# The opening by row block, the rotary embedding by transfers within SBUF, and three smaller edits in a two-block transformer kernel

## The diff under test

The opening loads xT and slot 0 in quarters, and PE runs the first four chunks side by side in four banks, row block by row block. All rotation products leave PE. In their place GpSimd (POOL) issues transfers within SBUF that copy the partner rows of a chunk to one of three buffers (four transfers a chunk, two where the width is 32); DVE multiplies the buffer by sines that hold the sign, the chunk by the cosines, and adds. Each pair's sums are first inverted as 128x8 and then copied out 64 times. The loads of the second block's w_in wait for earlier uses of their slots, and those of its w_out also for the read of y. Constants for the rotation matrices go.

```diff
-PROJ1 = [("qk", 0)]
-for _c in range(1, 8):
-    PROJ1 += [("qk", _c), ("rot", _c - 1)]
-PROJ1 += [("v", 0), ("rot", 7)] + [("v", t) for t in range(1, T)]
+PROJ1 = [("qk", c) for c in range(8)] + [("v", t) for t in range(T)]
 PROJ1 += [("u", c) for c in range(4)] + [("gate", t) for t in range(T)]
 PROJ1_ACT = ("qk", "u", "gate")
 
-PROJ2 = [("cq", 0), ("cq", 1), ("ckv", 0), ("kr", 0), ("ssq", 0), ("na", 0), ("ssq", 1), ("krrot", 0), ("na", 1)]
-PROJ2 += [("uq", h) for h in range(MLA_H)] + [("na", 2)] + [("uqrot", h) for h in range(MLA_H)]
-PROJ2 += [("na", 3)] + [("uk", c) for c in range(MLA_H // 2)] + [("swa", 0)] + [("uv", t) for t in range(T)]
-PROJ2 += [("swa", 1), ("swarot", 0), ("swa", 2), ("swarot", 1), ("swa", 3), ("swarot", 2), ("va", 0), ("swarot", 3)]
-PROJ2 += [("va", t) for t in range(1, T)]
+PROJ2 = [("cq", 0), ("cq", 1), ("ckv", 0), ("kr", 0), ("ssq", 0), ("na", 0), ("ssq", 1), ("na", 1)]
+PROJ2 += [("uq", h) for h in range(MLA_H)] + [("na", 2), ("na", 3)] + [("uk", c) for c in range(MLA_H // 2)]
+PROJ2 += [("uv", t) for t in range(T)] + [("swa", c) for c in range(4)] + [("va", t) for t in range(T)]
 PROJ2_ACT = ("cq", "ckv", "kr", "na", "ssq", "uq", "uv", "swa")
+
+
+ROPES2 = [("kr", 0)] + [("uq", h) for h in range(MLA_H)] + [("swa", c) for c in range(4)]
+
+
+def rows_moved(w):
+    return [(HD * h + n * s, HD * h + n * (1 - s), n) for h in range(2) for s in range(2)
+            for n in [8 if w == "qk" else HD // 2]] if w in ("qk", "swa") else [
+        (HD, HD + MLA_ROPE // 2, MLA_ROPE // 2), (HD + MLA_ROPE // 2, HD, MLA_ROPE // 2)]
+
+
+BUFFER = {"qk": (0, 1, 2, 0, 1, 2, 0, 1), "kr": (0, 1, 2, 0, 1, 0, 1, 2, 0, 1, 2)}
...
+        moved = [probs[:, 1024:1536], probs[:, 1536:2048], probs[:, 0:512]]
...
-            for half in range(2):
-                ks = slice(4 * half, 4 * half + 4)
-                sp.dma_start(xT[:, ks], a["xT"].rearrange("(k p) s -> p k s", p=P)[:, ks]).then_inc(x_in[half].sem, 16)
-                sp.dma_start(slot[0][:, ks], w_in1[:, ks, 0:512]).then_inc(x_in[half].sem, 16)
+            for q in range(4):
+                ks = slice(2 * q, 2 * q + 2)
+                sp.dma_start(xT[:, ks], a["xT"].rearrange("(k p) s -> p k s", p=P)[:, ks]).then_inc(x_in[q].sem, 16)
+                sp.dma_start(slot[0][:, ks], w_in1[:, ks, 0:512]).then_inc(x_in[q].sem, 16)
...
-            for s, w, (c0, n) in [(i, w_in2, c) for i, c in enumerate(IN2)] + [(4, w_out2, (0, 512)),
-                                                                               (5, w_out2, (512, 512))]:
+            def free1(s):
+
                 if SET1_OF[s] == "gu":
-                    sp.wait_ge(ex1["gu"].sem, ex1["gu"].at(n_rounds * (RUNS1 * 2)))
+                    sp.wait_ge(ex1["gu"].sem, ex1["gu"].at(extra * (RUNS1 * 2) + (RUNS1 * 2 - (s in (1, 2)))))
                 else:
-                    sp.wait_ge(ex1["dn"].sem, ex1["dn"].at(n_rounds * (RUNS1 * 4)))
-                load2(s, w, 0, c0, n)
+                    sp.wait_ge(ex1["dn"].sem, ex1["dn"].at(extra * (RUNS1 * 4) + (RUNS1 * 4 - 2 * (s == 3))))
+
+            extra = sp.value_load(rounds_i[0:1, 1:2], min_val=0, max_val=S // C - 1)
+            for s in (1, 2, 3, 0):
+                free1(s)
+                c0, n = IN2[s]
+                load2(s, w_in2, 0, c0, n)
+            for t in range(T):
+                sp.wait_ge(y_in[t].sem, y_in[t].at(16))
+            for s in (4, 5):
+                free1(s)
+                load2(s, w_out2, 0, 512 * (s - 4))
...
+            for b in range(3):
+                pool.memset(moved[b], 0.0).then_inc(moved_clear.sem, 1)
+            pool.wait_ge(moved_clear.sem, 3)
+            for c in range(8):
+                pool.wait_ge(took1_a.sem, nth(PROJ1, PROJ1_ACT, PROJ1.index(("qk", c))))
+                if c >= 3:
+                    pool.wait_ge(qk1_ready.sem, c - 2)
+                for to, src, n in rows_moved("qk"):
+                    pool.dma_start(moved[c % 3][to:to + n, :], qk1[src:src + n, c, :]).then_inc(moved_in[c % 3], 16)
...
+                def move(r):
+
+                    w, i = ROPES2[r]
+                    x = {"kr": kr_raw, "uq": qk2[:, 8 + i, :], "swa": qk2[:, 4 + i, :]}[w]
+                    pool.wait_ge(took2_a.sem, took2_a.at(nth(PROJ2, PROJ2_ACT, PROJ2.index((w, i))), l))
+                    pool.nop(nofuse=True)
+                    if r >= 2:
+                        pool.wait_ge(rope2.sem, rope2.at(max([1] + [q + 1 for q in range(r) if of2[q] == of2[r]]), l))
+                        pool.nop(nofuse=True)
+                    for to, src, n in rows_moved(w):
+                        pool.dma_start(moved[of2[r]][to:to + n, :], x[src:src + n, :]).then_inc(moved_in[of2[r]], 16)
+
+                for r in range(1 + MLA_H):
+                    move(r)
...
+            for k in range(K):
+                if k % 2 == 0:
+                    pe.wait_ge(x_in[k // 2].sem, 32)
+                for i in range(4):
+                    mm = pe.matmul(bank[i][:, :], slot[0][:, k, i * P:(i + 1) * P], xT[:, k, :], start=(k == 0),
+                                   stop=(k == K - 1))
+                    if k == K - 1:
+                        mm.then_inc(proj1.sem, 1)
             for n, (w, i) in enumerate(PROJ1):
+                if n < 4:
+                    continue
...
-                elif w == "rot":
-                    pe.wait_ge(first_in.sem, 16)
-                    pe.wait_ge(took1_a.sem, nth(PROJ1, PROJ1_ACT, PROJ1.index(("qk", i))))
-                    mm = product(b, [(tab(FIRST_AT, "rot"), qk1[:, i, :])])
...
-                    elif w == "krrot":
-                        pe.wait_ge(took2_a.sem, took2_a.at(nth(PROJ2, PROJ2_ACT, PROJ2.index(("kr", 0))), l))
-                        pe.nop(nofuse=True)
-                        mm = product(b[HD:MLA_D, :], [(tab(SECOND_AT, "rot_mla")[HD:MLA_D, :], kr_raw[HD:MLA_D, :])])
...
-                    elif w == "uqrot":
-                        pe.wait_ge(took2_a.sem, took2_a.at(nth(PROJ2, PROJ2_ACT, PROJ2.index(("uq", i))), l))
-                        pe.nop(nofuse=True)
-                        mm = product(b[HD:MLA_D, :], [(tab(SECOND_AT, "rot_mla")[0:MLA_D, :], qk2[0:MLA_D, 8 + i, :])])
...
-                        v.reciprocal(rb.rearrange("p (t j x) -> p t j x", t=T, j=2),
-                                     spread(sums.rearrange("p (j t) -> p t j", j=2), 3, HD))\
+                        v.reciprocal(sums, sums).then_inc(chain.sem, 1)
+                        v.wait_ge(chain.sem, chain.next())
+                        v.tensor_copy(rb.rearrange("p (t j x) -> p t j x", t=T, j=2),
+                                      spread(sums.rearrange("p (j t) -> p t j", j=2), 3, HD))\
                          .then_inc(sg["inverse"].sem, 1)
...
+                x, m = qk1[:, c, :], moved[c % 3]
+                v.wait_ge(moved1[c % 3].sem, moved1[c % 3].at(moved_by(qk_plan, c)))
+                v.tensor_tensor(m, m, sin1, ALU.mult).then_inc(c1.sem, 1)
+                v.tensor_tensor(x, x, cos1, ALU.mult).then_inc(c1.sem, 1)
+                c1.next()
+                v.wait_ge(c1.sem, c1.next())
+                v.tensor_tensor(x, x, m, ALU.add).then_inc(qk1_ready.sem, 1)
+                v.wait_ge(qk1_ready.sem, c + 1)
             for n, (w, i) in enumerate(PROJ1):
                 if w in PROJ1_ACT:
                     continue
                 v.wait_ge(proj1.sem, n + 1)
-                b = bank[n % 8][:, :]
-                if w == "v":
-                    v.tensor_copy(v1[:, i, :], b).then_inc(took1_v.sem, 1)
-                else:
-                    v.tensor_tensor(rot_tmp, b, sin1, ALU.mult).then_inc(took1_v.sem, 1)
-                    v.tensor_tensor(qk1[:, i, :], qk1[:, i, :], cos1, ALU.mult).then_inc(c1.sem, 1)
-                    v.wait_ge(c1.sem, c1.next())
-                    v.wait_ge(took1_v.sem, nth(PROJ1, PROJ1_ACT, n))
-                    v.tensor_tensor(qk1[:, i, :], qk1[:, i, :], rot_tmp, ALU.add).then_inc(qk1_ready.sem, 1)
-                    v.wait_ge(qk1_ready.sem, i + 1)
+                v.tensor_copy(v1[:, i, :], bank[n % 8][:, :]).then_inc(took1_v.sem, 1)
...
+                def rope(r):
+
+                    w, i = ROPES2[r]
+                    part = slice(0, P) if w == "swa" else slice(HD, MLA_D)
+                    x = {"kr": kr_raw, "uq": qk2[:, 8 + i, :], "swa": qk2[:, 4 + i, :]}[w][part, :]
+                    dst = kr_new[part, :] if w == "kr" else x
+                    cos, sin = (tab(SECOND_AT, n + ("" if w == "swa" else "_mla"))[part, :] for n in ("cos", "sin"))
+                    m = moved[of2[r]][part, :]
+                    v.wait_ge(moved2[of2[r]].sem, moved2[of2[r]].at(moved_by(ROPES2, r), l))
+                    v.tensor_tensor(m, m, sin, ALU.mult)
+                    v.tensor_tensor(dst, x, cos, ALU.mult).then_inc(c.sem, 1)
                     v.wait_ge(c.sem, c.next())
-                    v.wait_ge(took2_v.sem, took2_v.at(nth(PROJ2, PROJ2_ACT, n), l))
```

(76 more changed lines are left out.)

22 lines of the change are left out of this document (6 added, 16 removed).

## What the kernel has to compute

```python
def first_block(...):                       # DEPTH = 1
    for layer in range(DEPTH):
        proj = h @ w_in[layer]              # 1024 -> 2560: q, k, v, u, gate
        q = apply_partial_rope(q, cos, sin) # the first 16 of a head's 64 columns
        k = apply_partial_rope(k, cos, sin)
        attn_out = dilated_mixture_attention(q, k, v)
        sgu_out = spatial_gating(u, vs, ...)
        mix = jnp.concatenate([attn_out, sgu_out], -1) @ w_out[layer]
        h = layer_norm(DEEPNORM_ALPHA * h + mix, ...)
        moe = hierarchical_moe(h, ...)      # top-1 group, top-2 experts
        h = layer_norm(DEEPNORM_ALPHA * h + moe, ...)

def apply_partial_rope(t, cos, sin):
    t1, t2 = t[..., :half], t[..., half:ROT_DIM]
    return jnp.concatenate([t1 * cos - t2 * sin, t2 * cos + t1 * sin, t[..., ROT_DIM:]], -1)

def apply_rope(x, cos, sin):                # second block: window and latent heads
    x1, x2 = jnp.split(x, 2, axis=-1)
    return jnp.concatenate([x1 * c - x2 * s, x2 * c + x1 * s], axis=-1)
```

## Baseline

| what | value |
|---|---|
| median of 3 runs | 2306.4 us (2303.84 to 2311.92) |
| profiled execution, its own time | 2313.13 us |
| its span in the trace | 2311.4 us |
| PE busy | 2053.1 us (89%) |
| DVE, ACT, POOL busy | 673.4 us (29%), 409.7 us (18%), 180.1 us (8%) |
| mean granted clock of PE | 0.952 |
| chain that ended last | PE 52%, issue 25%, DMA 15%, DVE 7%, ACT 1% |

### Profiler output for the unedited kernel

One profiled execution on the slowest core, in us unless ns is written; L12 is line 12 of the kernel. 1 busy time (PEld: TensorE's weight loads), 2 busy tenths in 40 slices (PEclk: granted clock), 3 DMA queues, 4 the chain that ended last, 5 costly groups with the idle time before them and its releaser, 6 DMA issues.

```text
span 2311.4 us, 23964 instructions
## 1 busy us (share of the span) xinstructions
PE 2053.1 (89%) x8824; PEld 946.0 (41%) x8824; DVE 673.4 (29%) x1218; ACT 409.7 (18%) x846; POOL 180.1 (8%) x193
## 2 busy tenths in 40 slices
PE   7997968878199989699999999799989699999996
PEld 3444434333134544354444443335544344444442
DVE  2115431110523574501111111242773311111112
ACT  0023011111111451101111111211551111111111
POOL 3004001110000033000000000000240000000000
PEclk9998979999599989899999999899999799999998
DMA  9022049997711110269999999511010399999995
GB/s 346 1 78 107 30 189 425 424 423 306 300 54 73 37 33 2 97 284 427 429 428 429 428 429 425 210 73 73 8 26 32 135 427 430 428 429 428 429 428 246
DMA packets 69457, 578.19 MB, mean 250 GB/s; under 512 B 8400, under 2 KB 12560, under 8 KB 36224
## 3 DMA queue, kind: packets, MB, share of 16 engines
q1 hardware_dynamic: 58544, 547.64, 57.0%
q0 software_dynamic: 9744, 25.31, 3.5%
q10 hardware_dynamic: 1088, 4.19, 0.5%
HBM read 572.91 MB, written 12.58 MB: 253 GB/s over the span
## 4 chain that ended last, share of the span: by engine, by line
PE 52%; issue 25%; DMA 15%; DVE 7%; ACT 1%; SPq 0%; DVEq 0%; POOLq 0%; ACTq 0%; POOL 0%
PE bank L760 26%; PE bank L849 11%; DMA ring<-in_w_gate_up 7%; DMA ring<-in_w_up 4%; PE bank L792 3%; PE bank L824 2%; PE bank L842 2%; PE bank L803 2%; PE bank L883 2%; DVE arena L1476 2%; PE bank L779 1%; DMA arena<-rows_x,arena 1%; DMA ring<-in_w_down 1%; PE bank L768 1%; DMA ring<-in_w_in 1%
## 5 line engine op out<-in xcount | busy, mean ns | idle before, releaser
L849 PE MATMUL bank<-ring,arena 128*64 128x512 f32 x3072 | 669.9, 594 | 11.8 <-DMA ring<-in_w_up 6.1
L849 PEld LDWEIGHTS bank<-ring,arena 128*64 128x64 f32 x3072 | 217.0, 137 | 448.2 <-issue 423.0
L760 PE MATMUL bank<-xT_or_o,ring 128*128 128x512 f32 (+1 forms) x528 | 231.5, 593 | 0.0
L842 PE MATMUL bank<-ring,arena 128*64 128x512 f32 x768 | 182.5, 628 | 39.7 <-DMA ring<-in_w_gate_up 28.3
L760 PE MATMUL bank<-ring,xT_or_o 128*128 128x512 f32 (+1 forms) x512 | 208.2, 566 | 0.0
L1565 DVE TENSOR_TENSOR arena<-arena,bank 128x512 f32<-128x512 f32 x32 | 22.0, 687 | 614.4 <-PE bank L849 614.4
L760 PE MATMUL bank<-arena 128*128 128x128 f32 (+4 forms) x1228 | 175.8, 299 | 6.1 <-DVE arena L1532 5.5
L760 PEld LDWEIGHTS bank<-arena 128*128 128x128 f32 (+1 forms) x1228 | 151.4, 197 | 47.4 <-issue 42.5
L760 PEld LDWEIGHTS bank<-xT_or_o,ring 128*128 128x128 f32 (+1 forms) x528 | 97.3, 185 | 130.2 <-issue 127.9
L760 PEld LDWEIGHTS bank<-ring,xT_or_o 128*128 128x128 f32 x512 | 97.0, 190 | 107.7 <-issue 91.4
L842 PEld LDWEIGHTS bank<-ring,arena 128*64 128x64 f32 x768 | 62.0, 144 | 148.7 <-issue 147.6
(11 more groups left out here) (273 smaller groups left out, 1624.6 us busy)
## 6 DMA issues: line engine op xcount, KB each, us to landing
ring<-in_w_down SPq DMA_DIRECT2D x80, 2048.0 KB, 18.5
ring<-in_w_gate SPq DMA_DIRECT2D x64, 2048.0 KB, 19.8
ring<-in_w_up SPq DMA_DIRECT2D x64, 2048.0 KB, 22.9
ring<-in_w_gate_up SPq DMA_DIRECT2D x32, 2048.0 KB, 21.3
ring<-in_w_in SPq DMA_DIRECT2D x8, 2048.0 KB, 21.3
ring<-in_w_out SPq DMA_DIRECT2D x6, 2048.0 KB, 20.7
arena<-rows_y ACTq DMA_DIRECT2D x4, 1024.0 KB, 13.3
tables<-in_second_const POOLq DMA_DIRECT2D x3, 1328.0 KB, 13.4
```

Of the source, the lines that this page charges most:

```text
L760: mm = pe.matmul(o, lhs, rhs, start=(i == 0), stop=(i == len(pairs) - 1))
L842: mm = pe.matmul(o[C * n:C * n + C, :], lhs, rhs, start=(i == 0), stop=(i == len(pairs) - 1))
L849: mm = pe.matmul(o[C * half:C * half + C, :], lhs[k], krows[s0 + part][:, k - 4 * part, half * 512:(half + 1) * 512], start=(k == 0), stop ...
```

## Forecast, written ahead of the run

TensorE was taken to set the time where the change acts. Opening 4.5, rotation products 26, attention 36 and reading y 4.5 sum to 71 us saved: 2235 us, between 2212 and 2264, chance of faster 0.94.

## Timing with the edit

Change in run time: -3.4%.

| | before | after |
|---|---|---|
| median | 2308.9 us (4 runs, 2303.84 to 2311.92) | 2228.9 us (4 runs, 2227.48 to 2232.1) |
| ratio after to before | | 0.9658, 95% interval 0.9634 to 0.9681 |
| span of the profiled execution | 2311.4 us | 2230.4 us |
| PE, DVE, POOL busy | 2053.1, 673.4, 180.1 us | 2013.7, 630.0, 233.5 us |
| mean granted clock of PE | 0.952 | 0.955 |

What follows compares the result with a forecast made beforehand.

Steps and rivals of the forecast that it cites:

- the opening: Start of the kernel: first four chunks end at about 39 us with quarters instead of 43.6 us, a gain of 4 to 5 us.
- the landing of the first quarter: In the opening: TensorE was estimated to start near 9 us, where its first product had begun at 12.61 us.
- 4 us at half clock: In the opening, after the start: some 4 us at half clock, then the rest of the 64 records at 0.43 us.
- Rotation products: Projections on TensorE: 30 products of 0.86 us, 8 in the first block and 11 in each of two layers, save 26 us.
- the transfers' latency: Transfers and VectorE's three operations per chunk run while TensorE computes values, u and gate; little latency was expected to return.
- The feared case: Small transfers wait behind weight loads and VectorE holds TensorE some 4 us in each of 30 chunks: 2355 us; chance slower 0.04.
- Attention: Reciprocal of 3.34 us, 20 times, replaced by about 1 us; some 2.3 us back in most pairs, plus a little clock: 36 us.
- a little: Attention: the clock that the gaps on TensorE cost, counted as a small addition within the 36 us.
- Reading y: First tile's read of y, 8.35 us beside the loads of w_out, estimated at 4 us alone: a gain of 4 to 5 us.
- the expert stages, paced by weight loads: Expert stages begin only when TensorE gets there, so what is saved ahead of them stays saved; no gain of their own counted.

## Looking back

### Why the prediction was right, and where its sizes were off

The forecast was 71 us less, 2235 us, within 2212 to 2264 us; measured were 80 us less, 2228.9 us. Its direction and its main terms hold, and the sum was short by the opening and by a term that it did not have.

**What made the kernel faster.** The main cause is the short reciprocal. It took VectorE 3.34 us for each pair of heads, and TensorE stood idle for it 32.9 us in 16 waits. As 128x8 with a copy it costs 0.65 us. Put alone into the kernel before, it took the time from 2306.2 to 2269.0 us, 37 us of the 80. Second come the 30 rotation products that left TensorE: with them put back the kernel took 2259.5 us, and the stages ahead of the attentions grew by 6.6, 10.1 and 10.1 us, 26.7 us. The rest is the opening (8 us in its stage), 2 to 4 us where y is written and read, and 5 to 7 us through the place of the weight ring in SBUF.

**The opening was to give 4 to 5 us; it gave 8.** The step that failed is the landing of the first quarter, guessed at 9 us. It landed at 5.94 us, and TensorE began at 5.98 us. Its next term, 4 us at half clock, was near: TensorE's records stood 0.86 us apart, the spacing of 1.2 GHz, until 10.3 us, and 0.43 us, that of 2.4 GHz, from there, with no further wait for a quarter. (The profile's granted clock reads 1.00 for both stretches, so this level is told by the spacing alone.) The kernel before had kept the wider spacing for 6.45 us; no run shows why it was less here. With the opening alone the first attention began at 152.6 instead of 161.0 us, and the kernel took 2300.7 instead of 2306.2 us, 7.5 us less at equal granted clock (an estimate from the clock and time of 33 runs).

**Rotation products, 26 us forecast, 26.7 us measured.** The forecast that the transfers' latency would be hidden holds: after the edit TensorE ran 256 records of products in a row without a wait. A transfer within SBUF took 0.50 us of GpSimd's time to issue and landed after 1.7 us at best. VectorE had encoded the first block's last chunk at 69.6 us, 0.7 us before its next bank was full, while the attention began at 146.4 us. The feared case (VectorE behind small transfers, 2355 us) did not come.

**Attention, 36 us forecast, 34 us by stage.** The sum is right by luck, because two errors met. The first block gained 13.6 us for four pairs, 3.4 us each, more than the 2.3 us that were forecast for a pair. TensorE's pauses of 1.9 to 2.9 us for the reciprocal had also lowered its clock: behind the first, eight matmuls took 1.67 us that took 1.08 us after the edit, and the granted clock of the stage (third from the end) rose from 0.86 to 0.96, as these windows of the kernel before and the kernel after show:

```profile
161.04:218.57 57.53, 44.74 (x256) 23.46 (x258) 37.74 (x94) 32.08 (x89) 23.32 (x23) 0.86 0.43 165
```
```profile
146.37:190.29 43.92, 39.02 (x257) 21.00 (x258) 27.91 (x98) 31.54 (x89) 23.75 (x23) 0.96 0.56 217
```

The forecast had only "a little" for this. The second block gained only 12.5 and 8.2 us. Its window heads now end before the bias tables of the neighbourhood heads are ready: VectorE waited 3.55 us for GpSimd, TensorE stood for 2.83 and 0.88 us and then ran at half clock (granted clock 0.50), 1.98 us for what takes 1.08. With four of the tables' loads issued earlier the stage fell from 109.3 to 104.0 us and the kernel to 2218.8 us, 10.5 us below the one after. The forecast read who waits for the reciprocal and did not ask which producer, so far in time, would be late for a faster stage.

**Reading y, 4.5 us forecast, 3.8 us in the stage.** The forecast had the read of the first tile at 4 us instead of 8.35 us; it took 5.71 us, and 6.91 us in a second trace, so the read gave 1.4 to 2.6 us. The rest is the write of y, which the forecast did not count: 6.60 and 7.25 us instead of 7.97 us. With the order of the loads changed alone the stage shortened equally, but the whole time did not change by more than its uncertainty (ratio 0.9993, 0.9983 to 1.0004); at equal granted clock it comes to 2.5 us (an estimate from the clock and time of 35 runs). Of the 80 us this term is the least certain.

**The term that was missing.** The forecast took the expert stages, paced by weight loads, to stay as they were. The change took 160 columns of constants out of a tile, and the ring of weights behind it moved from byte 130944 of each partition, 128 past a multiple of 256, to 130304, a multiple of 256. The weight loads rose from 427-430 to 430-432 GB/s, and the last layer's last stage shortened by 3.8 us. (A 2 MB load of down weights landed 16.9 instead of 18.5 us after its issue; at this rate 2 MB take 4.9 us, so most of that time it waits, and the rate is the measure.) Lengthening the tile again by those 640 bytes brought 428 GB/s back and cost 5 to 7 us. In the kernel before, the ring's allocation moved to another multiple of 256 took the medians from 2310.1 to 2298.4 us by itself, 7 us of it at equal granted clock. The same stage of the first layer shortened by 4.0 us, but over all kernels it does not follow the ring's place, and its cause is open.

The Trainium skill, page "DMA: Bandwidth & Descriptors", section "How a descriptor splits into AXI transactions", says that a descriptor which starts off a 256-byte multiple has its first transaction begin at the boundary below, at the cost of unused beats. An estimate by that page, for the 16384 bytes that a 2 MB load of expert weights puts into each of 128 partitions, is 516 beats instead of 512, 0.8%. (Packets of this size carry 86% of the bytes that the loads' queue moves in the trace.) The rate changed by 0.7%, 428 to 431 GB/s, so direction and size agree; no trace shows the beats themselves, and no run varied the distance in smaller steps.

### What to carry to other kernels

When an elementwise result is only repeated, invert first and repeat by a copy: here 0.65 us for 3.34 us, and worth 37 us since TensorE had waited for it in 16 of 20 pairs. Before a stage is made faster, list what other engines prepare for its end (tables, loads) and when each is ready; the first that is late sets the new time. After any change of a tile's length, look where the big DMA targets start: an edit that touches no instruction of a load-paced stage can speed it or slow it. And where an edit is worth a few microseconds and leaves TensorE's pauses alone, compare runs at equal granted clock: here 0.001 of it stood for 1.3 to 1.5 us.

### What the runs showed of the hardware

- The start of a DMA target in SBUF matters: 428 GB/s for a stream of 2 MB loads with the target 128 bytes off a multiple of 256, 431 GB/s on one.
- VectorE and GpSimd hold each other up. A copy of 128x512 within SBUF took 0.43 us alone and 2.03 us beside GpSimd's 2.06 us operations on the bias tables, and ended 0.3 us after the last of them. With the tables' loads earlier, VectorE's 128x8 operation just ahead of it took 1.83 instead of 0.19 us and ended with GpSimd's, while a copy out of PSUM kept its 0.42 us. Six copies on GpSimd took 3.39 us in the kernel before and 5.70 us after, beside the encoding on VectorE, whose operations took 0.98 to 1.09 us there instead of 0.68:

```profile
801.93 4.12 POOL L779 TENSOR_TENSOR arena<-tables,arena 128x896 f32<-128x896 f32 x2
804.30 2.03 DVE L1510 COPY arena<-small 128x512 f32<-128x512 f32 x1
```
```profile
797.81 4.13 POOL L781 TENSOR_TENSOR arena<-tables,arena 128x896 f32<-128x896 f32 x2
799.80 0.42 DVE L1497 COPY arena<-bank 128x256 f32<-128x256 f32 x1
800.14 1.83 DVE L1506 TENSOR_TENSOR small<-small 128x8 f32<-128x8 f32 x1
```

  The Trainium skill, page "SBUF — State Buffer", section "Who interferes with whom", says that the two share a port pair, held by one of them for a whole instruction. The first two cases agree with that, since VectorE's operation ended when GpSimd's did or just behind it; the third shows only that both slow down.
- The same attention stage of the same kernel took 118.3 us at a granted clock of 0.97 and 121.8 us at 0.93. Pauses of 2 to 3 us on TensorE were followed by matmuls at half clock (granted clock 0.50 in a stretch behind one); with the last of them gone the stage ran at 1.00.
- Small transfers within SBUF, issued by GpSimd, landed 1.7 us after issue at best, with a median of 5.1 us beside the opening's weight loads and 1.9 us in the second block, where DMA was nearly idle.
